# Recurrence stage: gate tiles dealt 6, 6, 2, 2 and input tiles 1, 4, 3, 0 over the quarters of a head

## The chip, the cores and the metric

One Trainium2 chip runs the same program on its 8 cores; each core computes one of the 8 batch elements. The time of a run is the device time of the slowest core, in microseconds. The engines are TensorE (PE in the profile), VectorE (DVE), ScalarE (ACT), GpSimd (POOL) and SyncE (SP); the last one only issues DMAs here.

## What is computed

A diffusion backbone block over 4096 latent tokens of width 1024, with a context prefix of 256 tokens. The part in question is the RG-LRU branch of the token mixer, 8 heads of 128 channels:

```python
def lru_coeffs(u, ga_w, ga_b, gx_w, gx_b, lam):
    r = sigmoid(einsum("bnhi,hij->bnhj", uh, ga_w) + ga_b)
    i = sigmoid(einsum("bnhi,hij->bnhj", uh, gx_w) + gx_b)
    log_a = -LRU_C * r * softplus(-lam)
    a = exp(log_a)
    mult = sqrt(maximum(-expm1(2.0 * log_a), 1e-12))
    return a, mult * (i * u)

u = dwconv1d(u_x, conv_w, conv_b)            # width 4, per channel
h_f, h_b = one scan forwards, one backwards  # h[t] = a[t] * h[t-1] + b[t]
r = ((h_f + h_b) * gelu(z_y)) @ w_r
g_f, g_r = split(sigmoid(z_g), 2)
merged = (g_f * fourier(z_f) @ w_f + g_r * r) @ w_o
```

z_x, z_y and z_g are columns of one input projection of the normalised tokens. A ConvFFN and a final RMSNorm follow. They are untouched.

## The kernel before

The kernel runs in stages: norm and first projections, Fourier transforms and context recurrence, the **recurrence stage** (lines 733 to 1183, about 306 to 942 us of the profile), the merge, then the ConvFFN. The change is in the recurrence stage alone.

**Head, quarter, segment.** The stage walks over 8 heads. A head has 8 segments of 1024 tokens: 4 for its first direction, 4 for its second. A quarter w (32 in all, `h, p = w // 4, w % 4`) takes two segments, so quarters p = 0, 1 are the first direction and p = 2, 3 the second.

**The chain of a segment.** Two gate steps (one for each 512 tokens) multiply the convolved input by GA and GX (L850, L852) into banks 0 to 3; ACT takes tanh of both (L882, L884), then exp (L890). The square of the decay is a second exp on ACT in quarters p = 0 and 3 (L896), and a multiplication on DVE in p = 1 and 2 (L975). Then ACT takes the root (L904), DVE makes the drive (L981, L985), scans (L1010, L1012) and, for the second direction, adds both scans and multiplies by the gelu branch (L1024, L1027). DVE and the root run one quarter apart: in quarter w DVE works off the segments of quarter w-1. ACT loads another function table ahead of the roots, ahead of the gelus and on going back to tanh and exp.

**The units beside it.** All other matrix work of the stage is cut into units of one 512-column bank, and the strings in BESIDE (L754) say which units PE does in which quarter, in order:
- `cv`: convolution, 4 matmuls; DVE evicts it to LU (L969). Half of the `cv` of a head are done in p = 3 of the head before.
- `zx`: input projection of the **next** head, 8 matmuls; DVE evicts it to ZXH (L963). This is the "input tile".
- `gf`, `gr`: merge gates of this head, 8 matmuls; ACT evicts them with a tanh into one of 6 buffers GR (L910), and SP stores the buffer to DRAM (L1165). These are the "gates".
- `zy`: gelu branch, 8 matmuls; ACT evicts (L917).
- `md`: a slice of the modulation, 32 matmuls of 2 columns; DVE evicts.

The units use banks 4 to 7 in turn, so unit u waits until unit u-4 has been evicted. SPLIT = (3, 5) places the gate steps: steps 0 and 1 of a quarter come first, then units 0 to 2, step 2, units 3 and 4, step 3, and the rest. ACT follows the same order (L919 to L944), with the two roots behind its last gate. A gate step needs the tanh of the step two before it.

**DVE's order in a quarter**: drive and scan of the first segment of the quarter before, its first two units, the square (p = 1, 2), `both` (the sum and the product, if second direction), drive and scan of the second segment, its remaining units, the square, `both`.

**Buffers and queues.** Gate number n (counted over the whole stage) writes GR[n % 6] and first waits until the store of gate n-6 has landed (L909). SP issues the stores in order, each behind its eviction; behind the gates of a p = 0 quarter it issues two stores of the result rows r_s (L1152), which wait for `both`. The three weight loads of a head and the conversions of later stages' weights (wu_s, wd_s, L1113, L1116) are issued by POOL. POOL loads the input weights WLX of head h+2 in p = 2 of head h; those of head 1 are loaded at the start of the stage.

Of the kernel before, what the change touches and what calls it, by code (L numbers as in the profile page):

```python
# [53 lines left out]
def build_program():  # L54
# [696 lines left out]

    BESIDE = ("cv cv gf gr gf gr cv cv gf gr gf", "zx gf zx gr zx gr zx gf gr", "md zx gr zx zx zx zy zy zy zy", "cv cv gf gr gf cv cv zy zy zy zy")  # L754
    LAST_BESIDE = ("cv cv gf gr gf gr cv cv gf gr gf gr", "gf gr gf gr gf gr gf gr", "md zy zy zy zy", "zy zy zy zy")
    SPLIT = (3, 5)
    unit_no, unit_evicted, unit_list = {}, [], {}
# [2 lines left out]
    def plan(w, kinds):  # L760
        h, p = w // 4, w % 4
        out = []
        for kind in kinds.split():
            head = h + 1 if kind == "zx" or (kind == "cv" and p == 3) else h
            if head > 7:
                continue
            k = head if kind == "md" else len([1 for key in unit_no if key[0] == kind and key[1] == head])
            unit_no[kind, head, k] = len(unit_evicted)
            who = "l_evd" if kind in ("cv", "zx", "md") else "l_eva"
            done[who] += 1  # L770
            out.append((kind, head, k, len(unit_evicted)))
            unit_evicted.append((who, done[who]))
        unit_list[w] = out

    plan(-1, "cv cv cv cv")
    for w in range(32):
        plan(w, BESIDE[w % 4] if w < 28 else LAST_BESIDE[w % 4])
    gate_no = {}
# [1330 lines left out]
```

## Time and profile before

| | us |
|---|---|
| timed runs: median (lowest to highest) | 2520.76 (2495.09 to 2705.79) |
| the profiled execution's own time | 2490.88 |
| its span on the slowest core, core 5 | 2489.2 |
| span of the fastest core, core 4 | 2459.2 |
| PE, DVE, ACT, POOL busy over the span | 89%, 70%, 50%, 23% |
| recurrence stage on core 5 | about 306 to 942 |

The profile records one execution. A row of a view by stretches gives the stretch, its length and the busy time of PE, PE weight loads, DVE, ACT and POOL in it, each with its number of instructions, then TensorE's granted clock as a share of full speed and the busy share of the DMA engines. Timelines give start, length, engine, line, operation, tiles and, in square brackets, the idle time of the engine ahead of it with what ended it. Matmuls overlap each other: one of 512 columns is shown with 0.38 us and the next starts 0.216 us after it.

### The profile page before, as it was taken

To read this page: it belongs to the slowest core of one execution; us is meant where nothing else is said; L and a number is where in the kernel's file an instruction comes from. 1 tells how busy PE (TensorE), PEld (TensorE's weight loads), DVE (VectorE), ACT (ScalarE), POOL (GpSimd) and SP (SyncE) were. 2 spreads that over 40 slices of the span, in tenths; PEclk is the share of its full clock that TensorE was granted. 3 is DMA by queue.
4 is the path that set the end of the run, shared out by engine and by line. 5 is a ranking of instruction groups with operands and counts; after the bars stand their busy time and mean duration, and the time that the engine had idled before them with its cause. 6 is when DMAs were issued, how large, how long until landed. Compare 5 with 4: busy or idle time off the path is not lost.

```text
span 2489.2 us, 36309 instructions; the slowest of 8 cores (2459.2 to 2489.2 us)
## 1 busy us (share of the span) xinstructions
PE 2220.6 (89%) x11288; PEld 1089.9 (44%) x11288; DVE 1742.2 (70%) x2069; ACT 1250.5 (50%) x2143; POOL 582.7 (23%) x960
## 2 busy tenths in 40 slices
PE   2984799988898976999989999998999899999996
PEld 1541444433343432445544555554444455554443
DVE  1774667887788875777759888872447888885234
ACT  3845688887888881445454444441114344443101
POOL 1000022221222100332331232224131223323222
PEclk8986899999999998999999999999999999999998
DMA  9636399999987477998853444447894444444785
GB/s 198 185 105 189 114 170 154 169 147 156 188 173 167 127 202 196 224 271 272 275 155 106 121 129 129 129 110 226 275 295 114 111 120 128 121 130 115 253 276 155
DMA packets 297994, 428.13 MB, mean 172 GB/s; under 512 B 80544, under 2 KB 206240, under 8 KB 297552
## 3 DMA queue, kind: packets, MB, share of 16 engines
q1 hardware_dynamic: 192336, 307.32, 42.2%
q0 software_dynamic: 105472, 118.50, 26.4%
q8 instruction: 96, 1.57, 0.3%
q14 instruction: 90, 0.74, 0.1%
HBM read 316.30 MB, written 130.13 MB: 179 GB/s over the span
## 4 chain that ended last, share of the span: by engine, by line
PE 66%; DMA 6%; ACT 6%; issue 5%; DVE 3%; SPq 2%; POOL 0%; DVEq 0%; ACTq 0%; POOLq 0%
PE ps L1630 23%; PE ps L840 12%; PE ps L1688 11%; PE ps L1660 7%; PE ps L1321 4%; PE ps L1310 3%; DMA gate_s<-GR 2%; PE ps L817 2%; PE ps L1303 2%; SPq L1576 2%; DMA row_s<-GC 1%; PE ps L1331 1%; DMA XQ<-x 1%; ACT LR L904 1%; PE ps L852 1%
## 5 line engine op out<-in xcount | busy, mean ns | idle before, releaser
L1630 PE MATMUL ps<-H,rgn 128*128 128x512 bf16 (+1 forms) x3520 | 635.5, 342 | 2.0 <-ACT U L1749 1.5
L1630 PEld LDWEIGHTS ps<-H,rgn 128*128 128x128 bf16 x3520 | 300.1, 98 | 342.2 <-issue 6.4
L1963 POOL DMA_DIRECT2D PB<-P x480 | 253.7, 605 | 584.1 <-DVE P L1883 495.8
L1854 DVE SCALAR_TENSOR_TENSOR ACG<-DU,TAP,ACG 128x1008 f32<-128x1008 bf16 (+1 forms) x224 | 280.5, 1252 | 1.7
L1854 DVE SCALAR_TENSOR_TENSOR ACV<-DU,TAP,ACV 128x1008 f32<-128x1008 bf16 (+1 forms) x224 | 280.5, 1252 | 1.2 <-DVE ACV L1854 0.5
L1749 ACT ACTIVATE U<-ps 128x512 bf16<-128x512 f32 x240 | 142.3, 600 | 276.7 <-PE ps L1630 251.8
L1660 PE MATMUL ps<-UT,DG 128*128 128x512 bf16 x960 | 227.2, 395 | 21.4 <-DMA UT<-U 11.4
L1883 DVE SCALAR_TENSOR_TENSOR P<-ps,SMALLS,GTG 128x512 bf16<-128x512 f32 x120 | 89.6, 746 | 149.0 <-ACT GTG L1793 96.7
L1660 PEld LDWEIGHTS ps<-UT,DG 128*128 128x128 bf16 x960 | 136.4, 146 | 100.2 <-issue 31.9
L1774 ACT ACTIVATE DU<-ps 128x512 bf16<-128x512 f32 x112 | 82.8, 743 | 154.8 <-PE ps L1630 154.6
L1802 ACT ACTIVATE JUNKN<-XR 128x1024 bf16<-128x1024 f32 x32 | 33.5, 1048 | 235.1 <-DVE XR L1914 235.1
L1688 PE MATMUL ps<-rgn,PB 128*128 128x512 bf16 x672 | 147.0, 379 | 0.0
L1793 ACT ACTIVATE GTG<-ps,SMALLS 128x512 f32<-128x512 f32 x120 | 82.9, 691 | 125.1 <-PE ps L1660 106.5
L1688 PE MATMUL ps<-wdh,PB 128*128 128x512 bf16 x648 | 141.7, 379 | 0.0
L981 DVE SCALAR_TENSOR_TENSOR LI<-LI,LR 128x1024 f32<-128x1024 f32 x64 | 78.0, 1219 | 90.6 <-ACT LR L904 90.6
L1413 POOL DMA_DIRECT2D x_s<-XQ x128 | 67.0, 530 | 300.0 <-DVE XQ L1396 298.9
L840 PE MATMUL ps<-HB,WLY 128*128 128x512 bf16 x512 | 117.3, 385 | 20.8 <-DVE ZXH L963 12.6
L1340 ACT ACTIVATE JUNKB<-XQ 128x1024 bf16<-128x1024 f32 x32 | 33.8, 1057 | 203.0 <-DVE XQ L1396 203.0
L1911 DVE TENSOR_TENSOR DT<-ps,G2ROW 128x512 f32<-128x512 f32 x64 | 43.8, 685 | 130.8 <-PE ps L1688 130.8
L840 PE MATMUL ps<-HB,WLR 128*128 128x512 bf16 x512 | 122.6, 383 | 9.1 <-ACT GR L910 9.1
L1321 PE MATMUL ps<-WO,MG 128*128 128x512 bf16 x512 | 120.8, 380 | 2.5 <-DVE MG L1385 2.5
L840 PE MATMUL ps<-HB,WLF 128*128 128x512 bf16 x512 | 122.2, 382 | 0.9 <-ACT GR L910 0.9
(190 smaller groups left out, 3697.9 us busy)
## 6 DMA issues: line engine op xcount, KB each, us to landing
UT<-U SPq DMA_DIRECT2D x480, 70.1 KB, 2.2
gate_s<-GR SPq DMA_DIRECT2D x128, 256.0 KB, 7.5
GG<-gate_s SPq DMA_DIRECT2D x64, 512.0 KB, 6.0
DG<-dg_s SPq DMA_DIRECT2D x60, 512.0 KB, 5.4
rgn<-wu_s SPq DMA_DIRECT2D x44, 512.0 KB, 6.4
rgn<-wd_s SPq DMA_DIRECT2D x40, 512.0 KB, 7.5
wdh<-wd_s SPq DMA_DIRECT2D x40, 512.0 KB, 6.8
XA<-x SPq DMA_DIRECT2D x8, 2048.0 KB, 13.0
```

The source lines that it names most:

```text
L840: ins = e.matmul(bank[:], lhsT=w[:, kc, :], rhs=HB[tile][:, kc, :], start=kc == 0, stop=kc == 7)
L981: e.scalar_tensor_tensor(out=i_[:], in0=i_[:], scalar=1.0, in1=r_[:], op0=ALU.add, op1=ALU.mult).then_inc(*inc("l_b"))
L1321: ins = e.matmul(ps[4 + hc][:], lhsT=MG[ob % 2][:, kc, j * 128:(j + 1) * 128], rhs=WO[kc // 4][:, kc % 4, hc * 512:(hc + 1) * 512], start= ...
L1630: ins = e.matmul(o, lhsT=panel[:, kc, wi * 128:wi * 128 + 128], rhs=rhs, start=kc == 0, stop=kc == 7)
L1660: ins = e.matmul(ps[4 + 2 * (g % 2) + wi][:].rearrange("p (i j) -> p i j", j=32), lhsT=DG[d % 3][:].rearrange("p c f -> p (c f)")[:, 4 * g ...
L1688: ins = e.matmul(ps[down_banks(u)[j]][:], lhsT=PB[:, c, t * 128:(t + 1) * 128], rhs=WDP[slot][:, c % 4, :], start=c == 0, stop=c == 21)
L1749: e.activation(out=dst, in_=bank[:].rearrange("p (i j) -> p i j", j=32), func=AF.Copy).then_inc(*inc("u_act"))
L1774: e.activation(out=rows[:, n // 2, n % 2], in_=bank[:].rearrange("p (i j) -> p i j", j=32), func=AF.Copy).then_inc(*inc("u_act"))
L1793: e.activation(out=GTG[n % 2][:], in_=ps[4 + 2 * (g % 2)][:], func=AF.Gelu_apprx_tanh, bias=FBQ[:, p_chunk(k), g:g + 1]).then_inc(*inc("v_ ...
L1854: ins = e.scalar_tensor_tensor(out=a, in0=src[:, r0 + lo:r0 + hi, c0 + dc:c1 + dc], scalar=w, in1=a, op0=ALU.mult, op1=ALU.add)
L1883: e.scalar_tensor_tensor(out=P[p_buffer(k)][:, g, :], in0=ps[5 + 2 * (g % 2)][:], scalar=FBQ[:, 22 + p_chunk(k), g:g + 1], in1=GTG[n % 2][ ...
L1963: e.dma_start(out=PB[32 * g:32 * g + 32, p_chunk(k), 512 * p:512 * p + 512], in_=P[p_buffer(k)][p:128:4, g, :]).then_inc(*inc("p_dmax" if ...
```

## The change

Only the strings of BESIDE change, for heads 0 to 6; the last head (LAST_BESIDE) keeps its own order. The number of units of each kind in a head stays: 8 `cv`, 8 `zx`, 8 `gf`, 8 `gr`, 8 `zy`, 1 `md`.

```diff
-    BESIDE = ("cv cv gf gr gf gr cv cv gf gr gf", "zx gf zx gr zx gr zx gf gr", "md zx gr zx zx zx zy zy zy zy", "cv cv gf gr gf cv cv zy zy zy zy")
+    BESIDE = ("cv cv gf gr cv cv gf gr gf gr zx", "zx gf zx gr gf zx gr gf zx gr", "md zx gf zx gr zx zy zy zy zy", "cv cv gf gr cv cv zy zy zy zy")
```

By quarter, before and after: gates 7, 5, 1, 3 and 6, 6, 2, 2; input tiles 0, 4, 4, 0 and 1, 4, 3, 0. In the first quarter the second pair of `cv` moves from places 6 and 7 to places 4 and 5, and the last unit is now a `zx`. The numbering of the gates, and with it which buffer each uses, follows from the strings.

## Rows read from the trace of the kernel before

**Rows 1.** Cores of the chip: span and mean granted clock.

```profile
core 5: 2489.2 us, clock 0.959
```

**Rows 2.** Busy time by stretches of one head, core 5 (two heads).

```profile
539.00:626.00 87.00, 74.76 (x353) 32.71 (x351) 65.25 (x56) 69.27 (x88) 18.09 (x18) 0.94 0.97 158
...
704.70:783.00 78.30, 71.26 (x353) 31.71 (x352) 64.96 (x57) 67.78 (x87) 18.36 (x18) 1.00 0.84 175
```

**Rows 3.** The same view, the four quarters of head 5.

```profile
704.73:725.41 20.68, 17.60 (x82) 7.68 (x80) 17.78 (x15) 17.77 (x25) 9.59 (x10) 1.00 0.93 142
725.41:743.92 18.51, 17.84 (x81) 7.68 (x80) 14.14 (x12) 14.68 (x19) 1.88 (x3) 1.00 1.11 222
743.92:765.76 21.84, 18.55 (x113) 8.53 (x112) 17.09 (x16) 18.46 (x21) 1.78 (x2) 1.00 0.78 192
765.76:783.04 17.28, 17.28 (x82) 7.83 (x80) 15.97 (x15) 16.88 (x23) 5.12 (x4) 1.00 0.51 142
```

**Rows 4.** Groups by line in head 5 (count | busy us, mean ns | idle before).

```profile
L840 PE MATMUL ps<-HB,WLF 128*128 128x512 bf16 x64 | 15.1, 379 | 0.0
...
L910 ACT ACTIVATE GR<-ps 128x512 f32<-128x512 f32 x16 | 9.1, 592 | 6.4 <-PE ps L840 6.4
...
L963 DVE CAST ZXH<-ps 128x512 bf16<-128x512 f32 x8 | 5.1, 675 | 0.0
```

**Rows 5.** Timeline of PE, the idle times of head 5 (start, length, [idle before]).

```profile
707.33 1.02 PE L817 MATMUL ps<-ZXH,LDG 128*128 128x512 bf16 x4 [1.57 <-ACT GTL L917]
...
721.96 1.89 PE L840 MATMUL ps<-HB,WLR 128*128 128x512 bf16 x8 [1.51 <-ACT GR L910]
...
760.59 2.75 PE L840 MATMUL ps<-HB,WLY 128*128 128x512 bf16 x12 [1.81 <-DVE ZXH L963]
```

**Rows 6.** Timeline of DVE, end of the first and start of the second quarter.

```profile
718.78 1.39 DVE L969 TENSOR_SCALAR LU<-ps,SMALLS 128x512 f32<-128x512 f32 x2
...
721.40 1.87 DVE L1027 TENSOR_TENSOR GTL<-GTL,LH 128x1024 bf16<-128x1024 bf16 x1
728.88 1.22 DVE L981 SCALAR_TENSOR_TENSOR LI<-LI,LR 128x1024 f32<-128x1024 f32 x1 [5.62 <-ACT LR L904]
```

**Rows 7.** Timeline of ACT, the same place.

```profile
726.34 1.28 ACT L904 ACT_TABLE_LOAD   x1
```

**Rows 8.** Timeline of ACT, third quarter of head 1.

```profile
430.07 0.58 ACT L910 ACTIVATE GR<-ps 128x512 f32<-128x512 f32 x1
...
433.32 1.24 ACT L890 ACTIVATE LA<-LR,cnegh 128x1024 f32<-128x1024 f32 x1
```

**Rows 9.** DMA queues in the middle of head 1 (packets, MB, share of engines).

```profile
q0 software_dynamic: 690, 2.79, 90.9%
q1 hardware_dynamic: 687, 1.25, 12.5%
```

**Rows 10.** Issues at 403.2, 404.3, 412.2 and 490.5, one each (last number: us to landing).

```profile
gate_s<-GR SPq DMA_DIRECT2D x1, 256.0 KB, 17.2
...
r_s<-GTL SPq DMA_DIRECT2D x1, 256.0 KB, 30.8
...
gate_s<-GR SPq DMA_DIRECT2D x1, 256.0 KB, 30.6
...
gate_s<-GR SPq DMA_DIRECT2D x1, 256.0 KB, 28.1
```

**Rows 11.** Issues of DMAs in heads 4 to 5, 640 to 700.

```profile
gate_s<-GR SPq DMA_DIRECT2D x13, 256.0 KB, 5.5
```

**Rows 12.** Timeline of ACT, two waits for a store (533 and 567).

```profile
533.26 0.60 ACT L910 ACTIVATE GR<-ps 128x512 f32<-128x512 f32 x1 [2.44 <-DMA gate_s<-GR]
...
567.22 0.60 ACT L910 ACTIVATE GR<-ps 128x512 f32<-128x512 f32 x1 [6.69 <-DMA gate_s<-GR]
```

**Rows 13.** Input weights of head 1: issue at 308.8, and their first use.

```profile
WLX<-w_in POOLq DMA_DIRECT2D x1, 256.0 KB, 16.4
...
325.26 1.89 PE L840 MATMUL ps<-HB,WLX 128*128 128x512 bf16 x8 [0.25 <-DMA WLX<-w_in]
```

## The prediction

> **What bounds the kernel now.** I read the views from the outside in. The cores first: core 5 is the slowest, at 2489.2 us [rows 1], so its trace is the one to follow. Then the busy time by head. From head 4 on each head of the recurrence stage is the same: head 5 takes 78.3 us with PE busy 71.3, ACT 67.8 and DVE 65.0, so no engine is full and PE has the least left, 7.0 us [rows 2]. The head from 539 to 626 took 87.0 us, and TensorE's clock was at 0.94 of its full speed in it. The quarters show where the 7.0 us lie: 3.1 in p = 0, 0.7 in p = 1, 3.3 in p = 2, none in p = 3 [rows 3]. PE's timeline gives them names [rows 5]: 1.57 us until ACT has evicted a gelu tile, 1.51 us until it has evicted a gate, 1.81 us until DVE has evicted an input tile. DVE and ACT wait too: DVE's first drive of the second quarter waits 5.62 us for the root on ACT [rows 6], which stands behind the seventh gate [rows 7]. So the stage is bound by a loop through three engines. A gate moved between quarters is worth only what it does to that loop.
>
> **The strings.** I count 8 gf, 8 gr, 8 zx in the four new strings as in the old ones, so no work goes away. Only the pace of heads 0 to 6 can change.
>
> **First term: the loop in one head.** I walk head 5 on its own clock with the durations of its rows: a unit of 8 matmuls takes PE 8 x 0.216 = 1.73 us (0.216 is the step that the front part reads off the timeline, 0.379 the shown length [rows 4]), a `cv` half of that, a gate eviction 0.59, an input tile's eviction 0.68 [rows 4].
> - p = 0. The seventh gate is gone, so the root's table load, at 726.34 before [rows 7], comes at 723.9. But the new input tile is PE's last unit and ends at about 724.9. DVE must evict it ahead of the second `both`. Before, `both` ended at 721.40 + 1.87 = 723.3 and DVE then stood idle until 728.88 [rows 6]. Now the eviction ends at 725.7, `both` (1.2 + 1.9 us) at 728.8, and the drive starts at 728.75. The earlier root is paid back: 0.1 us is won on DVE. PE trades its 1.5 us wait for two shorter ones (0.4 for a gate, 0.65 for the third `cv`, which DVE evicts from 718.78 + 0.6 on) and is 0.7 us early.
> - p = 1. One unit more on PE, 1.73 us. Its fifth unit waits about 1.6 us for DVE's first eviction, since DVE is no earlier. The quarter grows from 18.5 to 20.6 us; last gate, roots and the next drive come 1.4 us later than before.
> - p = 2. DVE evicts one input tile less in front of the second square: 0.68 us back, the rest of the lag stays at 0.8. The wait of 1.81 us [rows 5] stays, since the `zx` in that place is still evicted behind the second scan.
> - p = 3. One gate less for ACT and PE; DVE, which is full here, still ends 0.57 us later than before, and so PE's first `cv` of the next head.
> PE alone would need 20.0 + 20.6 + 21.75 + 15.9 = 78.2 us a head, DVE 78.3 + 0.57 = 78.9. The later one counts: **+0.6 us a head**, +3.5 over the six heads 1 to 6. The bounds are -0.7 (all of PE's gain of p = 0 kept) and +1.4 (the lag of p = 1 kept), so -5 to +10 over seven heads.
>
> The trace's repeated gap of the same length in each head has a second reading. The Trainium skill (Perfetto Trace Analysis, Optimization Strategy) says that such a gap can mean too few SBUF or PSUM buffers for the next tile. By that the four banks would be the lack, the order would do nothing and this term would be zero. The rows name a different evictor for each gap, so I keep the walk.
>
> **Second term: head 0.** The new `zx` at the end of p = 0 needs head 1's input weights at about 322.5. They were issued at 308.8 and took 16.4 us, to 325.1; the first `zx`, then one place behind the gate steps, already waited 0.25 us for them [rows 13]. PE now waits some 2.6 us in a quarter in which DVE has no lagging work to cover it. With the longer p = 1 and the shorter p = 2 and 3, **+2.5 us**; bounds 0 and +4. In later heads the input weights were there at least 10 us before this place.
>
> **Third term: the buffers of the gates.** There are six. The gate in p = 2 was the 13th of its head and reused the buffer of the 7th, the last of p = 0. Now the 13th and the 14th are both in p = 2 and reuse those of the 7th and 8th, the first two of p = 1. In heads 4 and 5 a store lands after 5.5 us [rows 11] and this is harmless. In heads 1 and 2 it is not. There POOL's weight conversions fill the DMA engines: in 30 us queue 0 moved 690 packets and SP's queue 687, one for one, 2.79 MB against 1.25 MB [rows 9]. 1.25 MB in 30 us is 42 GB/s, 6 to 7 us for each 256 KB block, and SP's blocks queue up behind each other. In head 1 the 7th store, issued at 403.2, landed after 17.2 us at 420.4; then came the two result stores, the second at 404.3 + 30.8 = 435.1; the 8th, issued at 412.2, landed after 30.6 at 442.8 [rows 10].
> In the new order the result stores go ahead of the 7th gate. It is then fourth in this line and lands near 435, the 8th fifth, near 443. ACT asks for the first buffer at 430.07 and for the second just ahead of its exp, near 433.3 [rows 8]. Both times shift by head 0's 2.5 us, and the conversions with them only where the queue runs empty. So ACT waits about 4 and then another 5 us, 9.6 us at the second gate. Behind that wait stand a tanh step, an exp, the second square on DVE, both roots and the gelus. 1.8 us of it fall into slack that PE and DVE have there (the 1.81 us wait for one), so **+7.8 us** in head 1.
> In head 2 the 8th store was issued at 490.5 and landed at 518.6 [rows 10]; ACT would ask for it at about 511.5 plus the shift. The stall of head 1 lets the DMA engines catch up by 2 to 3 us. That gives a wait of some 4 to 6 us and **+4 us**.
> Against it stand the waits of today: ACT waited 2.44 us at 533 and 6.69 us at 567 for a store [rows 12]. The first goes, as p = 3 of head 2 has one gate less and the stalls ahead give the queue time; the second mostly, as the first gate of p = 1 now comes some 6 us later than the seventh gate did. **-6.3 us**, of 9.1.
> Together +5.5; bounds: -9 (no new wait, both old ones gone) and +25 (full waits of 9.6 in heads 1 and 2, with nothing absorbed or given back, and 5 for the clock, which fell in the stretch with the long waits [rows 2]). I take the value near the middle, from the blocks' places in the queue.
>
> **Sum.** 3.5 + 2.5 + 5.5 = 11.5 us on the profiled execution's 2490.9: 2502. The slowest core should stay among those that start the stage late, as 5. The timed runs shown lie 4 to 215 us above the profiled one, the median 30 above. I take the lowest as the nearest undisturbed run: 2495.1 + 11.5 = **2507 us**. A measurement of this kernel can tell about 2% (50 us) from no change; this is 0.5%.
>
> **Rivals.**
> - **No store wait.** The result stores may come behind the first gates of p = 1, or the conversions end earlier. Then 3.5 + 2.5 - 9.1 = -3, 2492 us. For it: today's line had the 7th store in before the jam. Against it: `both` ends near the end of p = 0 in the walk, 4 us ahead of the first gate. Still no change by 2%.
> - **Long waits on the crowded cores.** Where DMA lags more than on core 5, ACT could wait up to 20 us in head 2, and that core becomes the slowest: +25 to +45, 2520 to 2540 us. Against it: such cores had 8 to 30 us to spare.
> - **The ring of buffers stalls every head, slower by over 2%.** ACT waits at the second gate of p = 2 in all seven heads for the full 9.6 us: 67 + 3.5, 2566 us. It decides from 50/7 = 7.1 us a head. Against it: from head 4 on the stores land within 5.5 us in the median [rows 11], and ACT has some 20 us between storing and reuse.
> - **The bubbles close, faster by over 2%.** All of PE's 7.0 us in seven heads is 49 us, with the 9.1 us of store waits 58: 2437 us. It takes nearly every one of them, and PE's two shorter waits in p = 0 speak against it.
>
> **How the numbers follow.** Forecast 0.55, no store wait 0.30, crowded cores 0.08, slower 0.05, faster 0.02. The range goes from the low bound of the loop in the second case (2492 - 5 = 2487) to the third case's upper end, 2540, which also holds a median that stands as far above the lowest run as today's (2532): 2487 to 2540. Faster by over 2% 0.02, within 2% 0.93, slower 0.05.
>
> **What would show it.** In head 5 of the new profile: DVE's first drive of p = 1 right behind `both` with no wait for the root; p = 1 at 20.6 us on PE and p = 3 under 16.5; a head of 78.9 us. In head 0: PE waiting 2 to 3 us for WLX. In heads 1 and 2: ACT waiting for `gate_s<-GR` in p = 2 for 9 and 5 us, and the wait at 567 gone or short. Heads of under 78 us would refute the first term; no ACT wait on stores in p = 2 of head 1 the third; waits on stores in heads 4 to 6 would make the slower rival true.

## The result and the profile after

The changed kernel is slower by 0.63%: the ratio of its times to those of the kernel before is 1.0063, with a 95% interval of 1.0033 to 1.0092. The medians over all runs, 2513.0 us after and 2510.2 us before (22 runs each), lie closer, because some executions of either kernel run in a slower state, with a lower clock on a die, which the ratio leaves out and the medians take in. The two profiled executions took 2510.9 and 2490.9 us, 20.0 us apart. All eight cores moved: their mean span went from 2475.4 to 2497.3 us.

The view of the cores of the changed kernel, the slowest and the fastest (span, mean granted clock), which answers to [rows 1]:

```profile
core 6: 2509.3 us, clock 0.954
core 7: 2481.8 us, clock 0.965
```

Busy time by stretches on core 6. The first four are heads 1, 2, 3 and 5, from PE's first gate step of the head to the next head's; the last four are the quarters of head 5. They answer to [rows 2] and [rows 3].

```profile
383.35:473.72 90.37, 74.23 (x354) 32.13 (x352) 64.32 (x57) 67.50 (x86) 16.89 (x19) 0.94 0.95 138
473.72:569.93 96.21, 75.72 (x353) 32.53 (x352) 64.41 (x57) 67.87 (x87) 16.33 (x19) 0.93 0.90 137
569.93:649.27 79.34, 72.53 (x354) 32.21 (x352) 64.43 (x57) 68.69 (x88) 17.00 (x19) 0.98 0.86 156
727.76:806.26 78.50, 71.16 (x353) 31.64 (x352) 64.33 (x57) 68.07 (x87) 17.56 (x19) 1.00 0.83 175
...
727.76:748.40 20.64, 17.75 (x82) 7.61 (x80) 15.32 (x14) 18.86 (x26) 9.48 (x11) 1.00 0.90 129
748.40:768.40 20.00, 19.15 (x90) 8.52 (x89) 16.83 (x15) 14.04 (x19) 1.67 (x3) 1.00 1.11 241
768.40:790.25 21.85, 18.55 (x114) 8.55 (x113) 17.46 (x16) 19.55 (x24) 1.78 (x2) 1.00 0.74 182
790.25:806.26 16.01, 15.70 (x73) 6.96 (x72) 14.73 (x14) 15.61 (x21) 4.64 (x4) 1.00 0.49 141
```

Read it from the bottom. A head in which nothing waits for a gate store takes 78.5 us instead of 78.3: the new deal costs next to nothing in itself. Its quarters are 20.6, 20.0, 21.85 and 16.0 us instead of 20.7, 18.5, 21.8 and 17.3, so what p = 1 lost p = 3 gave back. Heads 1 and 2 are another matter: 90 and 96 us, with hardly more busy time on DVE and ACT and a TensorE clock below full speed.

Waits of ACT on core 6 over the whole stage, then during PE's p = 2 of head 1 and of head 2 (engine and line, what it waited for, total us, times, longest). ACT runs behind PE there: two of the three waits in the last row belong to the last gates of p = 1.

```profile
ACT GR L910 <- DMA gate_s<-GR: 43.3, 9, 11.7
...
ACT GR L910 <- DMA gate_s<-GR: 14.1, 2, 11.7
...
ACT GR L910 <- DMA gate_s<-GR: 23.4, 3, 9.7
```

On core 5 of the kernel before that wait was 10.3 us in all. The timeline of ACT shows each one (start, length, [idle before]):

```profile
445.15 0.60 ACT L910 ACTIVATE GR<-ps 128x512 f32<-128x512 f32 x1 [11.68 <-DMA gate_s<-GR]
...
449.36 0.60 ACT L910 ACTIVATE GR<-ps 128x512 f32<-128x512 f32 x1 [2.46 <-DMA gate_s<-GR]
...
517.50 0.60 ACT L910 ACTIVATE GR<-ps 128x512 f32<-128x512 f32 x1 [7.06 <-DMA gate_s<-GR]
524.76 0.60 ACT L910 ACTIVATE GR<-ps 128x512 f32<-128x512 f32 x1 [6.67 <-DMA gate_s<-GR]
...
543.65 0.60 ACT L910 ACTIVATE GR<-ps 128x512 f32<-128x512 f32 x1 [9.72 <-DMA gate_s<-GR]
```

The rows at 445 and 449 are the 13th and 14th gate of head 1. In head 2 the 5th and 6th gate of p = 1 (517 and 525) wait as well, and then the 13th (544). Where the buffers were is seen at their issues: the store of the 7th gate of head 1 and that of head 2, one each (last number: us to landing).

```profile
gate_s<-GR SPq DMA_DIRECT2D x1, 256.0 KB, 32.8
...
gate_s<-GR SPq DMA_DIRECT2D x1, 256.0 KB, 40.7
```

The first was issued at 412.3 and landed at 445.1; ACT's gate began 0.1 us later. The second, issued at 502.9, landed at 543.6, and ACT's gate again began 0.1 us later.

The queues in the middle of head 2, 503 to 536 us (packets, MB, share of the engines):

```profile
q0 software_dynamic: 626, 3.14, 90.5%
q1 hardware_dynamic: 624, 1.13, 10.5%
```

Packet for packet again, as in [rows 9]: SP's stores get 34 GB/s, 7.7 us for each 256 KB block. The Trainium skill says the same of one engine (DMA: Bandwidth & Descriptors, Queues, rings and completion order): it goes round the queues that have work, one packet of each in turn. So a queue with small packets gets fewer bytes; the trace agrees, with a mean of 1.8 KB a packet against 5.0 and nearly the same count of both.

**Where the 20 us are.** I took each head on each core, from ACT's first tanh of it to that of the next. Means over the eight cores, in us, before and after: head 0 76.9 and 76.3; head 1 78.4 and 89.3; head 2 82.0 and 94.7; head 3 80.9 and 79.3; heads 4 to 6 78.3 and 78.5 each. That is -0.6 + 10.9 + 12.7 - 1.6 + 0.6 = 22.0 us. Outside these heads hardly anything changed: the stage began 1.9 us later in the mean, and from the last head's first tanh to the end it took 1614.2 us after and 1616.2 before, while single cores differ by over 10 us there.

### The profile page after: what moved, and what is told of

It is laid out like the page before. It is cut to its first block, busy times and chain, and to the rows that moved or that the text cites. A ratio compares the mean times of both kernels' runs of the same rounds, so it can differ in the third digit from the quotient of the medians.

```text
span 2509.3 us, 36309 instructions; the slowest of 8 cores (2481.8 to 2509.3 us)
## 1 busy us (share of the span) xinstructions
PE 2226.5 (89%) x11288; PEld 1091.7 (44%) x11288; DVE 1738.9 (69%) x2069; ACT 1251.7 (50%) x2143; POOL 576.0 (23%) x960
## 4 chain that ended last, share of the span: by engine, by line
PE 63%; DMA 7%; issue 5%; ACT 5%; DVE 4%; SPq 2%; POOL 0%; DVEq 0%; ACTq 0%; POOLq 0%
PE ps L1630 22%; PE ps L1688 11%; PE ps L840 10%; PE ps L1660 7%; PE ps L1321 4%; DMA gate_s<-GR 3%; PE ps L1310 3%; SPq L1576 2%; PE ps L1303 2%; PE ps L817 2%; DMA row_s<-GC 1%; PE ps L1331 1%; DMA XQ<-x 1%; PE ps L852 1%; ACT LI L884 1%
## 5 line engine op out<-in xcount | busy, mean ns | idle before, releaser
L840 PE MATMUL ps<-HB,WLF 128*128 128x512 bf16 x512 | 122.0, 381 | 11.2 <-DVE ZXH L963 5.1
L910 ACT ACTIVATE GR<-ps 128x512 f32<-128x512 f32 x128 | 74.3, 591 | 87.1 <-PE ps L840 43.9
```

The lines of the kernel that those rows point to most:

```text
L840: ins = e.matmul(bank[:], lhsT=w[:, kc, :], rhs=HB[tile][:, kc, :], start=kc == 0, stop=kc == 7)
```

## The experiments

The forecast's mechanism, **theory A**: the 13th and 14th gate of a head reuse the buffers of the 7th and 8th, which in the new deal are both stored in p = 1, while the conversions hold up SP's stores. The rivals were put to it one by one. The conversions are not all alike. Those of w_up are copies of 704 KB, and of the six that a head issues at the end of p = 0, four are of this kind in head 1, six in head 2 and two in head 3. Head 0 has six of 512 KB there, heads 4 and 5 have small ones of w_down. The issues of the large burst where a run below moves it (head 6, core 3), then small ones (head 5 of the changed kernel, core 6):

```profile
wu_s<-w_up POOLq DMA_DIRECT2D x6, 704.0 KB, 28.6
...
wd_s<-w_down POOLq DMA_DIRECT2D x8, 256.0 KB, 11.2
```

In the lists below "waits" is ACT's total wait for gate stores in one core, and ranges are over the eight cores of the profiled execution.

### Gates alone

```diff
-    BESIDE = (... changed kernel ...)
+    BESIDE = ("cv cv gf gr cv cv gf gr gf gr", "zx gf zx gr gf zx gr gf zx gr", "md zx gf zx gr zx zx zy zy zy zy", "cv cv gf gr cv cv zy zy zy zy")
```

> Gates 6, 6, 2, 2 as in the changed kernel, input tiles 0, 4, 4, 0 as before. Theory A (buffer ring): the 13th and 14th gate of a head are both in p = 2 and wait for the stores of the 7th and 8th, which stand in SP's line behind the weight conversions. Then heads 1 and 2 stay 8 to 18 us longer than 78.3 us each, ACT waits 27 to 44 us in all for gate stores on each core, and the time is 0.5 to 1.0% above the kernel before. Rival B (DVE's order): the lengthening comes from the input tile at the end of p = 0, which holds back the sum of both scans. Then heads 1 and 2 go back to 78 to 87 us and the time is within 0.2% of the kernel before. Heads 4 to 6: both expect 78.0 to 79.0 us.

Measured: ratio to the kernel before 1.0057 (1.0039 to 1.0075). Waits 22.8 to 38.2 us; head 1 80.8 to 90.9, head 2 89.7 to 94.6, heads 4 to 6 78.75. The waits of ACT on its slowest core:

```profile
ACT GR L910 <- DMA gate_s<-GR: 34.7, 6, 11.3
```

The deal of the gates carries the loss. The tile at the end of p = 0 isn't needed for it. The profile is milder than expected: on four cores head 1 takes only 81 to 83 us, and in the mean 85.2 us against 89.3 in the changed kernel.

### Input tiles alone

```diff
-    BESIDE = (... kernel before ...)
+    BESIDE = ("cv cv gf gr gf gr cv cv gf gr gf zx", "zx gf zx gr zx gr zx gf gr", "md zx gr zx zx zy zy zy zy", "cv cv gf gr gf cv cv zy zy zy zy")
```

> Gates 7, 5, 1, 3 as before, input tiles 1, 4, 3, 0 as in the changed kernel. Theory A (buffer ring): only one gate in p = 2, it reuses the buffer of the last gate of p = 0, so the store waits stay at the level of the kernel before (0 to 10 us per core) and the time within 0.3% of it. Rival B (DVE's order): heads 1 and 2 take 88 to 98 us and the time is 0.5% or more above. Heads 4 to 6: 78.3 to 79.2 us.

Measured: 1.0021 (1.0005 to 1.0036). Waits 1.3 to 16.9 us, head 1 79.3 to 80.5, head 2 80.4 to 88.6. Slowest core:

```profile
ACT GR L910 <- DMA gate_s<-GR: 12.6, 3, 5.3
```

No store waits at all in head 1, so B falls, although two cores waited more than the 10 us expected. But each head without such waits takes 79.3 us, 1.0 more than before, which is 6 us over heads 1 to 6, the size of the 0.2%. The two halves of the change don't add up: gates alone 78.75, tiles alone 79.3, both 78.5. It looks as if the tile fitted into p = 0 only once a gate has left it; I did not follow that in the traces.

### The changed kernel with the conversions dealt evenly

```diff
-            convert(2 * w)
-            convert(2 * w + 1)
+            if w < 32:
+                convert(w if w < 10 else w + 16)
+            if w < 16:
+                convert(10 + w)
```

> The changed kernel, with the 48 weight conversions dealt evenly: one small one in each quarter 0 to 31 and one large one (w_up) in each quarter 0 to 15, instead of two in each of quarters 0 to 23. Same work, same bytes. Theory A (jam of conversions ahead of the stores): no longer six conversions in a row after p = 0, of which four to six large ones, so stores land sooner; ACT's waits for stores fall from 27 to 44 us per core to under 12 us, the stage gets 15 to 25 us shorter and the time is 0.2 to 0.6% below the kernel before. Rival C (the stores are slow by themselves or by the hardware queue's own load): waits stay above 25 us and the time stays 0.5% above.

Measured: 0.9996 (0.9983 to 1.0009). Waits 2.3 to 13.2 us, heads 1 and 2 78.5 to 86.1. Slowest core:

```profile
ACT GR L910 <- DMA gate_s<-GR: 10.8, 3, 5.1
```

The same work with the same bytes, and the whole loss is gone, though two cores still wait a little over 12 us. C falls: the stores aren't slow by themselves. The forecast gain under the kernel before did not come; the stage is back at its length of before and no shorter.

### The kernel before with the conversions dealt evenly

The same edit on the kernel before.

> The kernel before with the conversions dealt evenly in the same way. Theory A: its 0 to 10 us of store waits per core and the long head 2 or 3 (80 to 87 us) go to 78.3 us each; the time is 0.2 to 0.4% below the kernel before. Against the changed kernel with the same spread it shows the order alone: 0.2 us more per head there (78.5 against 78.3), that is no difference by the measurement. Rival C: unchanged, within 0.1%.

Measured: 1.0015 (0.9985 to 1.0045), no difference. Waits 0.0 to 11.2 us. Head 2 is shorter (78.3 to 82.0, where it had 79.3 to 85.7), but head 1 now has up to 86.9 us where it had 78.3 to 79.1. The waits have moved more than vanished, so the expected 0.2 to 0.4% was a miss. Beside the run before it this one shows the order alone, without bursts of conversions: 0.9996 and 1.0015, no difference that can be measured.

### Result stores later in SP's line

```diff
                     ...  # store of gate n
+                    if p == 1 and h > 0 and n == gates_before[w] + 1:
+                        sp_result(q, h - 1, 2)
+                        sp_result(q, h - 1, 3)
-            if p == 0 and h > 0:
-                sp_result(q, h - 1, 2)
-                sp_result(q, h - 1, 3)
```

> The changed kernel, but SP issues the two result stores behind the second gate store of p = 1 instead of behind the last of p = 0. Theory A (place in SP's line): the 7th and 8th gate store are then second and third in the line instead of fourth and fifth, each place worth 7 to 9 us in head 1. ACT's waits for gate stores in p = 2 of head 1 fall from 12 us to 0 to 4; over the core from 27 to 44 us to 10 to 25. But the result stores land later, near 445 to 450 us, and ACT's gelus of p = 2, which need them, ask at about 443, so a part may come back there: head 1 at 79 to 86 us instead of 88 to 91. Rival D (the jam as a whole decides, not the place): waits stay at 27 to 44 us, head 1 at 88 to 91.

Measured: 1.0026 (1.0004 to 1.0047). Waits for gate stores 8.6 to 16.0 us; head 1 82.4 to 86.7, head 2 87.6 to 90.8. Slowest core, where the gelus' wait for the result stores stands beside the gates':

```profile
ACT L922 <- DMA r_s<-GTL: 14.6, 2, 7.5
ACT GR L915 <- DMA gate_s<-GR: 8.6, 3, 4.8
```

Both parts came as expected: the two blocks that stood ahead of the 7th and 8th store were worth 3 to 8 us of head 1 (core by core against the changed kernel), and a share came back as a new wait of the gelus. The place in the line counts, and D falls. Yet head 2 stays long, and the kernel stays slower than before the change.

### Input tile of p = 0 two places earlier

The spread run, with

```diff
-"cv cv gf gr cv cv gf gr gf gr zx"
+"cv cv gf gr cv cv gf gr zx gf gr"
```

> The changed kernel with the conversions dealt evenly (as the spread run) and the input tile of p = 0 two places earlier: ... gf gr zx gf gr. Theory E (DVE's order in the loop): DVE evicts the tile about 3.4 us earlier, the sum of both scans ends that much earlier, and the first drive of p = 1 waits for ACT's root instead, about 1.2 us earlier than now. Heads 4 to 6 fall from 78.5 to 77.3 to 78.0 us, the time by 0.2 to 0.4% against the spread run. Rival F (the loop closes elsewhere, over ACT's tables and PE): 78.4 to 78.8 us, no change.

Measured: 1.0029 (1.0007 to 1.0051); heads 4 to 6 mostly 78.75 us. Theory E was wrong and rival F right. The timelines of core 3, quarter p = 0 of head 5 (it begins at 705.82):

```profile
725.94 1.23 DVE L1027 TENSOR_TENSOR GTL<-GTL,LH 128x1024 bf16<-128x1024 bf16 x1
730.04 1.23 DVE L981 SCALAR_TENSOR_TENSOR LI<-LI,LR 128x1024 f32<-128x1024 f32 x1 [2.88 <-ACT LR L904]
...
726.88 0.60 ACT L910 ACTIVATE GR<-ps 128x512 f32<-128x512 f32 x1 [1.13 <-PE ps L840]
727.50 1.28 ACT L904 ACT_TABLE_LOAD   x1
```

DVE is done 2.9 us before the drive, as intended, but now the last unit of PE is a gate, ACT evicts it at 21.1 us into the quarter (19.2 in the changed kernel), and the roots stand behind it. The drive starts at 24.2 us into the quarter, against 24.0. Whichever of the two is last, tile or gate, its evictor's next step is late. Waits were 5.8 to 23.4 us here, more than in the spread run; I have no run that says why.

### Gates 6, 6, 1, 3

The changed kernel with

```diff
-"md zx gf zx gr zx zy zy zy zy", "cv cv gf gr cv cv zy zy zy zy"
+"md zx gf zx zx zy zy zy zy", "cv cv gf gr gr cv cv zy zy zy zy"
```

> The changed kernel with the second gate of p = 2 moved to p = 3: gates 6, 6, 1, 3, input tiles as changed. Theory A (which buffer): the 13th gate is still in p = 2 and still reuses the buffer of the first gate of p = 1, the jammed one, so ACT still waits 20 to 40 us in all and heads 1 and 2 stay at 85 to 97 us. Rival G (two gates in p = 2 are one too many): with one gate there, as before the change, the waits fall to the 0 to 10 us of the kernel before.

Measured: 1.0064 (1.0037 to 1.0092). Waits 23.9 to 42.0 us, head 2 92.5 to 98.0; head 1 78.9 to 87.8, on four cores below the expected 85. Slowest core:

```profile
ACT GR L910 <- DMA gate_s<-GR: 42.0, 8, 9.8
```

One gate in p = 2, as before the change, and the loss stays: G falls. What counts is which store the 13th gate depends on. In head 1, where the 14th waited further, the head is 5 us shorter in the mean than in the changed kernel (84.1 against 89.3), so part of the wait goes with the 14th.

### All three edits

The changed kernel, conversions dealt evenly, tile two places earlier, result stores later.

> The changed kernel with all three: conversions dealt evenly, the input tile two places earlier, the result stores behind the second gate store of p = 1. Theory A and E together: store waits under 5 us on each core, heads 1 to 3 within 2 us of heads 4 to 6, these at 77.3 to 78.0 us; time 0.3 to 0.6% below the kernel before. Rivals D and F: no better than the spread run.

Measured: 0.9992 (0.9968 to 1.0016). Waits for gate stores 0.0 to 6.6 us, head 1 78.7 to 85.5, head 2 78.7 to 79.3, heads 4 to 6 78.75. The expected gain of 0.3 to 0.6% was a miss. The store waits are nearly gone, and still it is no faster than the kernel before: a head without waits is 0.45 us longer here, and the core with the 85.5 us waited 5.5 us for a result store.

### Moving one head's burst of conversions

POOL issues six conversions in a row at the end of p = 0 (those of quarters p = 0, 1 and 2), because its next step waits for PE's last input tile in p = 2. Here the six of one head are issued in head 6:

```diff
+            if w in (8, 9, 10):        # (4, 5, 6) in the second kernel
+                pass
+            elif w in (24, 25, 26):
+                convert(2 * (w - 16))  # (w - 20) in the second kernel
+                convert(2 * (w - 16) + 1)
+            else:
                 convert(2 * w)
                 convert(2 * w + 1)
```

> The changed kernel, but the six conversions that POOL issues in a row in quarters 8 to 10 (head 2) are issued in quarters 24 to 26 (head 6). Theory H (each head's own burst jams its own stores): head 1 stays at 87 to 91 us, head 2 falls from 89 to 98 us to 78.5 to 81, head 3 stays at 78 to 80. Rival I (the jam is carried over from the head before): head 2 stays over 86 us, since head 1 is as jammed as in the changed kernel. Heads 5 and 6 may grow by a few us where the six now stand.

> The changed kernel, but the six conversions of quarters 4 to 6 (head 1) are issued in quarters 24 to 26. Theory H: head 1 falls from 88 to 91 us to 78.5 to 81, head 2 stays at 89 to 98 although nothing is carried over into it. The forecast had supposed that a DMA queue that has caught up takes from head 2's wait: by that (rival J) head 2 falls to 79 to 86 us.

Measured, burst of head 2 moved: head 1 86.7 to 90.4 us, head 2 78.2 to 79.0, head 6 97.4 to 101.5 (78.5 in the changed kernel). Heads 1, 2, 5 and 6 on the slowest core, core 3:

```profile
386.33:475.92 89.59, 75.58 (x354) 32.45 (x352) 64.03 (x57) 68.09 (x88) 16.56 (x18) 0.94 0.96 139
475.92:554.81 78.89, 71.16 (x354) 31.67 (x352) 64.73 (x57) 68.08 (x87) 13.30 (x13) 1.00 0.56 113
712.16:790.66 78.50, 71.17 (x354) 31.68 (x352) 64.34 (x57) 68.08 (x87) 17.25 (x18) 1.00 0.84 176
790.66:890.73 100.07, 76.16 (x351) 32.62 (x349) 64.78 (x57) 67.99 (x88) 12.63 (x13) 0.87 0.89 164
```

Burst of head 1 moved: head 1 78.5 us on all cores, head 2 84.3 to 97.4 (seven of eight at 94 or more), head 6 92.5 to 97.6; ratio 1.0124 (1.0022 to 1.0226), from two runs only. For the other kernel there is no ratio; its profiled execution took 2508.4 us, beside 2488.7 to 2494.4 for the kernel before. Slowest core:

```profile
385.22:463.70 78.48, 71.17 (x354) 31.67 (x352) 64.33 (x57) 68.04 (x87) 13.26 (x12) 1.00 0.55 109
463.70:560.55 96.85, 75.99 (x354) 32.58 (x352) 64.77 (x57) 68.04 (x87) 16.31 (x18) 0.91 0.90 137
```

The jam goes where the burst goes. A head is long if a burst with four or six of the w_up copies is issued in its own p = 0, whatever the head before was like: I and J fall, and with J the forecast's idea that a stall in head 1 would help head 2. A burst of other conversions does not do it: heads 4 and 5 take 78.5 us, and in head 0 of core 6 the stores took up to 20.5 us to land and none was waited for. Most packets of queue 0 are of 5.6 KB beside the w_up copies, of 2 KB in head 0 and of 1 KB in head 5; whether the bytes or the packet size make the jam, no run separates. I had expected a few us in head 6; it got 14 to 23. SP's stores for a later stage (dg_s, two of 512 KB ahead of the result stores) are in its line there too, and may be why; no run separates them. Taking the burst out of one head ends that head's loss completely, which is the most direct proof of the cause here.

## Why the prediction was wrong

**The number.** The sum said 11.5 us slower, but the stated 2507 us is below the shown median of 2520.8, so read against that median it forecasts a small gain, and the kernel became slower. The step that failed is "I take the lowest as the nearest undisturbed run". I added the sum to 2495.1, an end of three runs, instead of keeping to one yardstick: on the median the same sum gives 2532, on the profiled execution 2502, a loss either way. What the runs showed in its place: a median before of 2510.2 over 22 runs, 15 us above that base, and a change of +0.63%, 15.8 us on 2510; the profiled executions differ by 20.0. That 2513.0 came within 6 us of 2507 is luck: it mixes a base that lay too low with a median that moved by only 2.8 us.

**The first term, the loop of a head:** forecast +0.6 us, measured +0.2 (78.50 against 78.30). The walk had p = 0 at 20.0 us and it took 20.6, p = 1 at 20.6 and it took 20.0; p = 2 took 21.85 and p = 3 16.0, within 0.1 us of the walk. PE's 1.51 us wait for a gate in p = 0 [rows 5] did become two shorter ones:

```profile
738.74 1.89 PE L840 MATMUL ps<-HB,WLF 128*128 128x512 bf16 x8 [0.26 <-ACT GR L910]
...
743.22 1.89 PE L840 MATMUL ps<-HB,WLF 128*128 128x512 bf16 x8 [0.87 <-DVE LU L969]
```

The rows of DVE and POOL at the end of p = 0 show the gap. After (core 6), then before (core 5):

```profile
748.67 0.69 DVE L963 CAST ZXH<-ps 128x512 bf16<-128x512 f32 x1 [4.93 <-PE ps L840]
749.28 1.22 DVE L1024 TENSOR_TENSOR LH<-LH,LHB 128x1024 f32<-128x1024 f32 x1
750.60 1.23 DVE L1027 TENSOR_TENSOR GTL<-GTL,LH 128x1024 bf16<-128x1024 bf16 x1
751.74 1.22 DVE L981 SCALAR_TENSOR_TENSOR LI<-LI,LR 128x1024 f32<-128x1024 f32 x1
...
743.93 1.04 POOL L1079 CAST LUB<-LU 128x1024 bf16<-128x1024 f32 x1 [7.56 <-DVE LU L969]
```

```profile
720.36 1.84 POOL L1079 CAST LUB<-LU 128x1024 bf16<-128x1024 f32 x1 [7.56 <-DVE LU L969]
```

The drive does start right behind `both` with no wait for the root, as forecast. But the product (L1027) took 1.23 us, and the walk had put 1.87, its length in [rows 6], where it ran beside POOL's cast. Moved back by the tile, it no longer meets the cast. The tile itself came later than walked (its eviction ended 21.6 us into the head, not 21.0). The two errors cancelled: the drive began 24.0 us into the head, just where the walk had it. So the hit on the drive is in part luck, and p = 1 is shorter by what p = 0 is longer.

**The second term, head 0's input weights:** forecast +2.5 us, measured -0.6. No core of the profiled execution waited for WLX. I had read the landing from core 5, 18.5 us after the stage began, which is the latest of the eight cores; on core 6 of the changed kernel it came 12.5 us after, ahead of its use at 15.5. The mechanism exists: with the tile in the same place, one core of the tiles-alone run waited 2.8 us for WLX and its head 0 took 79.8 us instead of 76.8, and one of the run with head 2's burst moved waited 2.7 us. A few more cores, in the spread run, the 6, 6, 1, 3 run and the earlier-tile run, waited 1.3 to 3.3 us. It is a matter of how late a core's DMAs are, and I priced it from one core as if it held for all.

**The third term, the ring of gate buffers:** the mechanism was right, its size was not, and its three parts can be checked one by one. Head 1: forecast +7.8 from waits of 9.6 us, measured +10.9 with 11 to 14 us of waits in p = 2 on the eight cores. The step that failed is "It is then fourth in this line and lands near 435". In [rows 10] the third block of the line, the second result store, landed at 435.1 and the fourth, the 8th gate's, at 442.8. The new line has the same places, one gate, two result stores, then the 7th gate, and the second result store, issued at 407.5, landed at 435.4:

```profile
r_s<-GTL SPq DMA_DIRECT2D x1, 256.0 KB, 27.9
```

The 7th gate's store, in fourth place, landed at 445.1, and the 8th's at 449.3. Head 3: forecast -6.3 for the old waits on core 5, measured -1.6 in the mean, as only half of the cores had had such waits in head 3. (2.44 us of the old waits, at 533, lie in the last quarter of head 2.) On core 5 itself the 6.7 us in p = 0 of head 3 went, but 8.4 us came in its p = 1. Head 2: forecast +4, measured +12.7, the largest miss. The same slip is in it: 518.6 is the landing of the fourth block, which in the new order is the 7th gate's, while the 8th gate's is fifth. Before, the fifth block of head 2, issued at 492.1, landed at 528.3:

```profile
gate_s<-GR SPq DMA_DIRECT2D x1, 256.0 KB, 36.1
```

The other failing step is "The stall of head 1 lets the DMA engines catch up by 2 to 3 us". They did catch up: between 462 and 467 us of core 6 they had nothing to move. It didn't help, as the burst of head 2 is issued by head 2 itself. Its first copy landed 15.2 us after its issue, where it had taken 22.0, and the 4th, 5th and 6th gate store of p = 0, issued beside it, took 18 to 31 us, where they had taken 7 to 8. So the landings of the 5th and 6th store of p = 0 became late too, and gates in p = 1 waited, which the forecast had not thought of. That the emptier queue let the burst in sooner fits these rows; no run isolates it, and with head 1's burst gone head 2 was as long.

**The rivals.** "No store wait" was false. "Long waits on the crowded cores" was close in size for head 2, yet wrong in that all cores had them, and no core became slowest for that reason alone. Head 3 had waits of at most 8.4 us on a core and heads 4 to 6 none, so 2% was not reached; the moved bursts show what it would have taken, a burst of w_up copies in each head. The bubbles did not close. The second reading of the gaps, too few banks, had the order do nothing: here the gap moved with the order, 1.51 us becoming 0.26 and 0.87, with the same four banks.

The sum over the stage was 11.5 forecast against 22.0 measured in the mean of the cores. The errors cancelled in part: +0.4 a head and +3 in head 0 were too high, and heads 1, 2 and 3 came out 3, 9 and 5 us above their terms.

## What to carry to other kernels

When units of work are moved between phases, number the buffers they use and ask of each reuse in which phase its store now lies: a ring that was deep enough by count can hang on the one store that sits in a jam. Write down the new line place by place, and take each landing from the block that held the same place before. A burst of large background transfers slows every small store that shares the engines with it, so try dealing such transfers evenly (it took away the loss of the changed kernel and gained nothing on the kernel before), and price their effect from the time at which they are issued, not from how full the queues are. A duration read beside another engine's work is the duration of that meeting; when a step moves, look for the same step in another place of the trace.

## What the runs showed of the hardware

**When DVE's sum or product meets POOL's cast, the later one is lengthened.** Over the eight cores of the kernel before, the bf16 product L1027 took 1.87 us in all 224 cases in which it overlapped POOL's cast L1079, and 1.23 us in all 32 others; after the change 1.87 in 176 and 1.23 in 80. The cast took 1.84 to 1.90 us when they met and 1.04 in the row above when they didn't. In all 400 of these meetings the cast had begun while the f32 sum L1024 ahead of the product was still running. The sum kept its 1.22 us, so the cast's extra time may come from the sum, and the product's from the cast. In the run with the earlier tile the f32 sum L1024, otherwise 1.22 us, took 1.84 where it met POOL's product L1071:

```profile
723.99 1.84 DVE L1024 TENSOR_TENSOR LH<-LH,LHB 128x1024 f32<-128x1024 f32 x1
...
723.69 1.06 POOL L1071 TENSOR_TENSOR LDG<-CCB,SMALLS 128x512 bf16<-128x512 bf16 x1
```

The Trainium skill (SBUF — State Buffer, SBUF: two separate sides) says that a DVE operation with two SBUF inputs and a GpSimd operation that reads SBUF take turns on one pair of ports, held for a whole instruction. The trace agrees: in these rows whichever began first kept its time, and the one that began later took 0.6 to 0.9 us longer.

**The clock fell in the long wait.** On core 6, in the quarter with 14.1 us of store waits, TensorE's granted clock was 0.84 and PE was busy 21.2 us for work that takes 18.6 us at full clock [rows 3]:

```profile
424.00:455.60 31.60, 21.23 (x113) 9.18 (x112) 14.74 (x14) 16.89 (x20) 1.81 (x2) 0.84 1.06 166
...
441.33:451.57 10.24, 5.57 (x14) 1.97 (x15) 0.00 (x0) 3.87 (x7) 0.00 (x0) 0.50 1.04 208
```

The second row shows where. PE had nothing to do from 437.1 to 446.0, waiting for a gate's eviction, and was at work again after that. The granted clock was at the lower of its levels, 1.2 GHz, from 441.3 to 451.6, and at 2.4 GHz in the rest of the quarter.
